# Order of the steps inside an attention tick: turn, product with values, scores

**Trace summary.** The page is one execution under the profiler, slowest core; times in us unless marked ns, Lnnn a source line. Parts: engine busy times, 40 slices in busy tenths (PEclk is TensorE's granted clock), DMA queues, the critical chain, the costliest instruction groups (busy, mean ns, idle before and its releaser), DMA issues.

```text
span 1087.9 us, 16484 instructions
## 1 busy us (share of the span) xinstructions
PE 1062.8 (98%) x5946; PEld 944.4 (87%) x5946; DVE 663.8 (61%) x1046; ACT 527.5 (48%) x1015; POOL 512.6 (47%) x258
## 2 busy tenths in 40 slices
PE   7999999999999999999999899999999999999996
PEld 6877788887889999999888888989898989899895
DVE  6466544655543335321724897877868687787776
ACT  6626555555665312221405753636363654646364
POOL 5422011020203320440914497777687777776773
PEclk9999999999999999999999999999999999999999
DMA  9511020202002211130530231312121121313102
GB/s 301 192 40 39 1 78 1 79 1 79 1 12 68 82 39 46 52 97 4 203 124 1 78 97 59 97 58 76 59 77 59 59 95 39 100 54 96 58 19 116
DMA packets 53494, 77.10 MB, mean 71 GB/s; under 512 B 5696, under 2 KB 32704, under 8 KB 53440
## 3 DMA queue, kind: packets, MB, share of 16 engines
q1 hardware_dynamic: 51216, 72.61, 20.5%
q10 hardware_dynamic: 2224, 3.77, 1.0%
HBM read 73.17 MB, written 3.19 MB: 70 GB/s over the span
## 4 chain that ended last, share of the span: by engine, by line
PE 93%; DVE 4%; issue 2%; ACT 1%; DMA 0%; DVEq 0%; SPq 0%; ACTq 0%
PE unit_ps L966 13%; PE unit_ps L968 12%; PE unit_ps L967 12%; PE score_ps L1137 4%; PE score_ps L1136 4%; PE score_ps L1134 4%; PE out_ps L1110 3%; PE turn_ps L1086 3%; PE out_ps L1167 3%; PE out_ps L1169 3%; PE out_ps L1168 3%; PE turn_ps L1167 2%; PE turn_ps L1168 2%; PE turn_ps L1169 2%; PE unit_ps L1137 2%; PE unit_ps L1136 2%
## 5 line engine op out<-in xcount | busy, mean ns | idle before, releaser
L883 POOL TENSOR_TENSOR ring_lo<-ring_whole,ring_hi 128x512 fp32r<-128x512 f32 x108 | 142.8, 1344 | 365.2 <-ACT ring_hi L1271 365.1
L966 PE MATMUL unit_ps<-ring_hi,act_hi 128*128 128x512 f32 x336 | 144.0, 429 | 1.4 <-DVE act_lo L2145 1.4
L967 PE MATMUL unit_ps<-ring_lo,act_hi 128*128 128x512 f32 x336 | 132.1, 393 | 0.0
L968 PE MATMUL unit_ps<-ring_hi,act_lo 128*128 128x512 f32 x336 | 132.0, 393 | 0.0
L914 POOL TENSOR_TENSOR lo_B<-raw_B,w_hi 128x1024 fp32r<-128x1024 f32 x32 | 92.9, 2903 | 39.9 <-ACT w_hi L1280 31.9
L966 PEld LDWEIGHTS unit_ps<-ring_hi,act_hi 128*128 128x128 f32 x336 | 75.2, 224 | 16.6 <-issue 7.0
L966 PE MATMUL unit_ps<-act_hi,ring_hi 128*128 128x384 f32 x256 | 87.0, 340 | 0.3 <-DVE mix_part L2077 0.2
L968 PE MATMUL unit_ps<-act_hi,ring_lo 128*128 128x384 f32 x256 | 85.7, 335 | 0.0
L967 PE MATMUL unit_ps<-act_lo,ring_hi 128*128 128x384 f32 x256 | 85.6, 334 | 0.0
L968 PEld LDWEIGHTS unit_ps<-ring_hi,act_lo 128*128 128x128 f32 x336 | 75.2, 224 | 9.7
L967 PEld LDWEIGHTS unit_ps<-ring_lo,act_hi 128*128 128x128 f32 x336 | 76.1, 226 | 7.9
(11 more groups left out here) (309 smaller groups left out, 2980.9 us busy)
## 6 DMA issues: line engine op xcount, KB each, us to landing
raw_A<-in_w_up SPq DMA_DIRECT2D x32, 512.0 KB, 4.5
raw_B<-in_w_down SPq DMA_DIRECT2D x32, 512.0 KB, 3.3
ring_whole<-in_w_in SPq DMA_DIRECT2D x48, 256.0 KB, 4.7
ring_whole<-in_w_in SPq DMA_DIRECT2D x64, 128.0 KB, 3.0
ring_whole<-in_w_out SPq DMA_DIRECT2D x16, 256.0 KB, 3.9
xT<-in_x_turned SPq DMA_DIRECT2D x16, 192.0 KB, 4.0
x_in<-in_x_prompt SPq DMA_DIRECT2D x4, 512.0 KB, 7.6
ring_whole<-in_w_a_out SPq DMA_DIRECT2D x16, 128.0 KB, 2.8
```

Source lines behind the costliest of these rows:

```text
L883: pool.tensor_tensor(ring_lo[:, slot, :], ring_whole[:, slot, :], ring_hi[:, slot, :].bitcast(F32), ALU.subtract).then_inc(lo_cut, 1)
L966: pe.matmul(out, sta[0], mov[0], start=first, stop=False)
L967: pe.matmul(out, sta[0], mov[1], start=False, stop=False)
L968: return pe.matmul(out, sta[1], mov[0], start=False, stop=last)
```

**Timings so far.**

| what | value |
|---|---|
| median of three runs | 1090.08 us |
| the profiled execution, its own time | 1089.77 us |
| its span in the profile | 1087.9 us |
| TensorE matmul busy (PE) | 1062.8 us, 98% |
| TensorE weight load busy (PEld) | 944.4 us, 87% |
| VectorE, ScalarE, GpSimd busy | 663.8, 527.5, 512.6 us |
| PE's share of the chain that ended last | 93% |
| granted TensorE clock, mean | 0.997 of full speed |
| from 100 to 340 us: PE, VectorE, ScalarE busy | 238.5, 123.7, 136.6 us of 240 |

**Reference program.**

```python
h = rmsnorm(x, g_mix); z = h @ w_in                       # q, k, v of A and B, gates ga, gb
...
s = jnp.einsum("bqkgd,bskd->bkgqs", qi, k) * scale        # A: scores
p = jax.nn.softmax(s, axis=-1)
o = jnp.einsum("bkgqs,bskd->bqkgd", p, v)                 # A: product with values
...
s = jnp.where(valid, jnp.einsum("bqghd,bqgjhd->bqghj", qi, kg) * scale, -jnp.inf)   # B: scores in a window
o = jnp.einsum("bqghj,bqgjhd->bqghd", p / den, vg)        # B: product with values, then the groups are combined
...
mixed = jax.nn.sigmoid(ga) * ya + jax.nn.sigmoid(gb) * yb
x = x + mixed @ w_out
u = jnp.square(jax.nn.relu(rmsnorm(x, g_mlp) @ w_up)); x = x + u @ w_down
y = rmsnorm(x, g_final)
```

**Patch.** In every tick of both branches the order on the list becomes turn, product with values, scores, softmax. In branch A the product moves ahead of the scores and the softmax; in branch B the scores move behind the turn and the product, and the product moves ahead of the softmax. All engines follow the list, so VectorE also copies the product out of PSUM ahead of the softmax of that tick. No instruction is added or taken away.

```diff
-            early = paired and i and units[i - 1][0] != "A"
+            early = False
             if early:
                 steps.append(("scores_pair", i))
             if 0 <= i - 2 < len(units):
                 steps.append(("turn_p", i - 2))
+            if 0 <= i - 3 < len(units):
+                steps.append(("pv", i - 3))
             if paired and not early:
                 steps.append(("scores_pair", i))
             if paired:
                 steps.extend([("softmax", i), ("softmax", i + 1)])
-            if 0 <= i - 3 < len(units):
-                steps.append(("pv", i - 3))
             if paired and units[i][0] == "A":
                 steps.extend([("divide", i), ("divide", i + 1)])
```

**Predicted.** TensorE was taken as the bound, busy 238.5 of 240 us from 100 to 340 us. Shape gaps saving 3.5 us, branch A zero and waits costing 2.5 us summed to about -1 us: 1089.2 us, 8 times in 10 between 1086.0 and 1093.5.

**After the run.** Change in run time: +0.7%.

The changed kernel took 1096.81 us (median of four runs, 1096.33 to 1098.86) beside 1089.59 us for the kernel before in runs on the same chip (1088.72 to 1090.6). The ratio is 1.007, with a 95% interval from 1.0054 to 1.0086: slower by about 7.2 us. The profiled execution took 1096.94 us, with a span of 1095.2 us.

A forecast was written before the change was run, and what follows sets the result against it.

The forecast's parts named there:

- The step that failed: Branch B's softmax: scores 1.2 to 1.6 us later; single-band pairs have slack, wide pairs wait, 2.5 us together.
- The sign of a late turn: Kernel before, wide pairs with eight exponentials on ScalarE: already release a turn late; one wait of about 2 us expected.
- The way to the other side: ScalarE's queued copies delay products, mostly B's, 0.5 us in some 15 pairs; near 1096 us; slower by over 0.2%: 0.27.
- Tile shapes: TensorE in branch B: three shape changes per paired tick instead of four, saving 2.5 to 4.5 us, say 3.5, over 15 pairs.
- Branch A: TensorE in branch A's 20 pairs: three shape changes remain in another order, giving about zero.

**Why the prediction was wrong.**

The forecast was 1089.2 us, between 1086.0 and 1093.5, with the largest chance on no difference. The measured 1096.81 us, 7.2 us slower than before, lies outside.

**The main cause.** In branch B the change moves the scores behind a turn and a product. That takes time from ScalarE at both ends: a pair's exponentials start later, and the next turn and product, with no scores ahead of them, are due earlier. At the seven larger waits of branch B the exponentials began 0.13 to 1.63 us later (6.1 us in all) and the step that waited was due 0.03 to 1.42 us earlier (6.5 us in all). ScalarE's list is one queue. Behind the exponentials stand the copies that free a PSUM bank for the next turn and that the next product reads. TensorE, which waited 0.2 us in this stretch before, now waits 3.2 us for turn banks and 4.9 us ahead of products. With ScalarE's list alone altered, so that those copies go ahead of the exponentials of a pair's second unit, the waits fell from 8.1 to 3.0 us and the time from 1096.81 to 1092.17 us. That shows the queue as the cause of most of the loss, 4.6 of 7.2 us. With the exponentials of the 12 widest units cut to one each the changed kernel took 1093.27 us, while the same cut did nothing in the old order (1089.33 beside 1089.73 us).

**The Trainium skill on that queue.** It says in "PSUM — Partial Sum Buffer", section "Engine vs sequencer instructions", that the queues of ScalarE and VectorE are strictly first in, first out; the trace agrees, as a turn made at 256.7 us was copied only at 260.35, behind the last exponential of a later pair.

**The step that failed.** The prediction held that single-band pairs of branch B have slack for scores that come 1.2 to 1.6 us later, and that only wide pairs (four segments a unit) wait, 2.5 us in all. Read from the weight loads the waits came to 9.16 us, 3.7 times that: 4.23 us behind wide pairs and 4.35 behind the others of branch B, for which nothing was put down. I had looked at one consumer of the exponentials, the turn of their own probabilities. The exponentials' own result was not the problem: each of the three late turns waited for the copy that frees its PSUM bank (1.46, 0.66 and 2.16 us), and these follow pairs of one or two segments, not the widest ones. The slack had to be counted to the first instruction in ScalarE's queue behind the exponentials that TensorE needs. It also shrank from a second end: in the old order the scores of the next tick stood ahead of the turn and the product and covered them. The prediction named this and gave it no price, but in the ticks without a wait the turn and the product come 0.81 to 1.35 us earlier, about as much as the scores come later (0.80 to 1.46 us). Three of the four product waits behind wide pairs (0.97, 0.70 and 0.92 us) come mostly from this end.

The sign of a late turn that the prediction took from the kernel before was none. The 0.33 us ahead of the turn at 300.68 us is the gap behind scores of two segments a unit, as ahead of the turn at 307.63 us, where nothing was waited for. What was to be seen there were two turns of branch A that waited for a copy on ScalarE to free their bank, the kind of wait that the change multiplied (waits of TensorE from 100 to 340 us, kernel before):

```profile
PE turn_ps L1086 <- ACT qkT L1509: 1.4, 2, 0.9
```

**The way to the other side.** The prediction named it: copies of turned probabilities, queued behind later exponentials, hold up the product, with an end near 1096 us. Its time was off by 0.8 us, but this was in part luck. Products held up are the larger half of what happened (4.9 of 8.1 us), in six places and not in some 15, hardly in branch A, and the turns held up for their bank (3.2 us) were not in it. I held it for the less likely case without following any one copy through ScalarE's list.

**Tile shapes: right in kind, somewhat too large.** One change of shape less in each of 15 pairs was to give 2.5 to 4.5 us, 0.17 to 0.3 us a pair. The gap ahead of the turn did go, but the nine ticks without a wait are only 0.14 to 0.17 us shorter, so an estimate of 2.2 us for all. The Trainium skill says in "TensorEngine Tiling (Array Packing)", section "Key Properties", that a change of tiling mode drains TensorE; the trace agrees in part, with a gap of 0.17 us or more at most such changes and none between a projection and a turn of the same shape, but also none behind the scores of wide pairs, where the shape changes too.

**Branch A: right in kind.** Zero was forecast for its 20 pairs. With the new order in branch A alone the kernel took 1090.37 us, a ratio of 1.0009 (1.0 to 1.0019), about 0.8 us more from the first scores to the end of branch B. The first product in the new order has 0.46 us ahead of it where the others have 0.17; in a later tick the three gaps sum to 0.7 us in either order, so the shapes cancel.

**What delays the softmax.** Where it is delayed in the change, that is by the place of the scores on TensorE. VectorE copies the product ahead of the softmax there, but that copy is mostly done when the scores arrive. In 12 of branch B's 16 pairs the masking of the scores starts 0.06 to 0.08 us behind their last matmul, in the other four, where the copy still runs, 0.14 to 0.33 us. One of the 12 (copy, then masking, which waited for the scores):

```profile
335.81 0.42 DVE L1960 COPY oT_b<-out_ps 128x256 f32<-128x256 f32 x1 [0.84 <-PE out_ps L1110]
336.90 0.69 DVE L1924 SCALAR_TENSOR_TENSOR probs<-score_ps,class_mask 128x512 f32<-128x512 f32 x1 [0.67 <-PE score_ps L1073]
```

So VectorE's list adds at most 0.26 us to the start of the softmax, in four pairs. By itself it can cost as much as the whole change: with only VectorE's list changed, and TensorE's scores still ahead of turn and product, the kernel took 1096.66 us, over 4 us of it from one late product and the lower clock behind it. With only the scores of branch B moved behind the turn, and still ahead of the product, 3.2 us of waits came, 2.3 at turns and only 0.9 ahead of products, and the kernel took 1091.64 us.

**What to carry to other kernels.**

When work is moved back on an engine that is full, follow its result through the queue of the next engine: what stands behind it there, and which of that does the full engine need next? Count that time from both ends, since a step that moves back lets another come earlier. Busy shares do not show this, as ScalarE was busy for 72.8 of the 137 us in the changed kernel and its lateness still set the pace. Where copies that free a buffer stand behind long, divisible work, putting them ahead of its second half can give back much of what a late start costs (here 4.6 of 7.2 us).

**What the runs showed of the hardware.**

An idle gap of 2.6 us on TensorE (from its last turn at 348.9 us to 351.5 us) was followed by a granted clock of 0.50, that is 1.2 instead of 2.4 GHz, from 352 to 354 us and of 0.69 over the next 2 us, and this cost about 1.6 us beyond the wait. In the changed kernel an idle gap of 1.70 us ahead of the same product left the clock at 1.00. The Trainium skill says in "TensorE: Matmul & The Clock Gate", Part 1, that the clock is gated by how busy TensorE has been; the trace agrees, as the clock fell behind the idle gap of 2.6 us. It made that one wait, 2.5 us, dearer by more than half.
